# Six weight tiles moved to different offsets modulo 512 bytes

**Profiler page.** One profiled execution on the slowest core, in us unless ns is written; L12 is line 12 of the kernel. 1 busy time (PEld: TensorE's weight loads), 2 busy tenths in 40 slices (PEclk: granted clock), 3 DMA queues, 4 the chain that ended last, 5 costly groups with the idle time before them and its releaser, 6 DMA issues.

```text
span 1301.5 us, 15335 instructions
## 1 busy us (share of the span) xinstructions
PE 1264.1 (97%) x5883; PEld 1003.9 (77%) x5883; DVE 687.3 (53%) x975; ACT 557.3 (43%) x849; POOL 400.8 (31%) x306
## 2 busy tenths in 40 slices
PE   7999999999999999999999998999989999999998
PEld 5777886878888888888888765655667888888886
DVE  4977434352236312211496444476467858668636
ACT  5596325352222212222464433655356355453442
POOL 4434532645555544544564431211400000000000
PEclk9999999999999999999999998999988999999999
DMA  6423121323333333332442231101216251512431
GB/s 178 155 57 95 50 65 49 113 75 113 98 97 97 97 99 96 97 94 85 113 97 76 72 64 49 49 33 33 81 37 205 79 182 33 178 49 65 146 114 65
DMA packets 193775, 118.10 MB, mean 91 GB/s; under 512 B 22740, under 2 KB 182688, under 8 KB 193320
## 3 DMA queue, kind: packets, MB, share of 16 engines
q1 hardware_dynamic: 192600, 114.17, 30.2%
q10 hardware_dynamic: 976, 2.90, 0.6%
q0 software_dynamic: 128, 0.07, 0.0%
HBM read 112.65 MB, written 4.47 MB: 90 GB/s over the span
## 4 chain that ended last, share of the span: by engine, by line
PE 82%; DVE 6%; ACT 3%; issue 1%; POOL 1%; DMA 0%; SPq 0%; DVEq 0%; ACTq 0%
PE bank L2274 14%; PE bank L2275 14%; PE bank L2276 14%; PE bank L1331 4%; PE bank L1333 4%; PE bank L1332 4%; PE aux L1345 3%; PE aux L1344 3%; PE aux L1343 3%; PE aux L1167 1%; PE bank L1227 1%; PE aux L1155 1%; PE aux L1243 1%; PE aux L1169 1%; DVE cc L1753 1%
## 5 line engine op out<-in xcount | busy, mean ns | idle before, releaser
L2234 POOL TENSOR_TENSOR wl<-raw,wh 128x512 fp32r<-128x512 f32 (+1 forms) x282 | 382.5, 1380 | 543.1 <-ACT wh L2647 543.1
L2647 ACT CAST wh<-raw 128x1024 fp32r<-128x1024 f32 (+1 forms) x177 | 183.2, 1039 | 293.9 <-PE bank L2276 239.5
L2274 PE MATMUL bank<-ah,wh 128*128 128x512 f32 x656 | 262.1, 399 | 0.5 <-DVE craw L3057 0.4
L2276 PE MATMUL bank<-al,wh 128*128 128x512 f32 x656 | 256.1, 390 | 0.0
L2275 PE MATMUL bank<-ah,wl 128*128 128x512 f32 x656 | 256.0, 390 | 0.0
L2274 PEld LDWEIGHTS bank<-ah,wh 128*128 128x128 f32 x656 | 123.4, 188 | 31.6 <-issue 6.5
L2276 PEld LDWEIGHTS bank<-al,wh 128*128 128x128 f32 x656 | 123.4, 188 | 26.0
L2275 PEld LDWEIGHTS bank<-ah,wl 128*128 128x128 f32 x656 | 123.5, 188 | 25.8 <-issue 1.2
L998 DVE TENSOR_TENSOR y<-bank,sg 128x512 f32<-128x512 f32 x22 | 15.2, 692 | 156.0 <-PE bank L2276 150.5
L2274 PE MATMUL bank<-yh,wh 128*128 128x512 f32 x240 | 93.5, 389 | 0.0
L2275 PE MATMUL bank<-yh,wl 128*128 128x512 f32 x240 | 93.4, 389 | 0.0
(11 more groups left out here) (468 smaller groups left out, 2225.2 us busy)
## 6 DMA issues: line engine op xcount, KB each, us to landing
raw<-in_w_up SPq DMA_DIRECT2D x54, 512.0 KB, 3.9
raw<-in_w_in SPq DMA_DIRECT2D x39, 512.0 KB, 3.9
raw<-in_w_down SPq DMA_DIRECT2D x24, 512.0 KB, 3.8
raw<-in_w_gate SPq DMA_DIRECT2D x22, 512.0 KB, 3.8
raw<-in_w_out SPq DMA_DIRECT2D x16, 512.0 KB, 3.6
quad_z<-in_w_down SPq DMA_DIRECT2D x12, 512.0 KB, 4.9
raw<-in_ple_gate SPq DMA_DIRECT2D x8, 512.0 KB, 3.8
raw<-in_w_down SPq DMA_DIRECT2D x8, 384.0 KB, 3.4
```

What stands on the lines that cost most here:

```text
L2234: nc.gpsimd.tensor_tensor(wl[pl.slot[b]][:, half], raw[b % RAW][:, half], wh[pl.slot[b]][:, half].bitcast(F32), ALU.subtract).then_inc(wl_ ...
L2274: nc.tensor.matmul(ps, h[:, c:c + P], mh[:, k, :], start=(n == 0), stop=False)
L2276: last = nc.tensor.matmul(ps, h[:, c:c + P], ml[:, k, :], start=False, stop=(n == nk - 1))
L2647: nc.scalar.copy(wh[pl.slot[b]][:, 0:w], raw_of(b)[:, 0:w]).then_inc(wh_ready, 1)
```

**Timings so far.**

| What | Value |
|---|---|
| Time, median of 2 runs | 1301.36 us (1301.33 to 1301.39) |
| Profiled execution, its span | 1301.5 us |
| TensorE matmuls, busy | 1264.1 us, 97% of the span, 5883 instructions |
| TensorE weight loads, busy | 1003.9 us, 77% |
| VectorE, busy | 687.3 us, 53% |
| ScalarE, busy | 557.3 us, 43% |
| GpSimd, busy | 400.8 us, 31% |
| Share of TensorE in the chain that ended last | 82% |

**Task.**

```python
# first block
proj = h @ w_in                       # 1024 x 3080
x = x + mixed @ w_out                 # 1024 x 1024
ff = silu(h @ w_gate) * (h @ w_up)    # 1024 x 2816, twice
x = x + ff @ w_down
gate = sigmoid(x @ ple_gate)
x = x + gate * (p @ ple_proj)
# second block
proj = a @ w_in_2                     # 1024 x 1960
mix = token_mixer(proj) @ w_out_2
y = square(relu(m @ w_up_2)) @ w_down_2   # 1024 x 4096 and back
```

**Change tried.** The tiles were allocated as `wh0, wh1, wh2, wl0, wl1, wl2`, each 4096 bytes a partition and each at the same offset modulo 512. Now they are allocated as `wh0, wl0, wh1, wl1, wh2, wl2`, and they begin 0, 32, 64, 128, 256 and 320 bytes past multiples of 4096 from the first. The tiles behind them move up by 320 bytes as far as the next padding, and by 256 behind it. No instruction is added or removed.

```diff
+PART_STEPS = (0, 32, 64, 128, 256, 320)
...
         raw = [sb(f"raw{i}", [P, WB]) for i in range(RAW)]
-        wh = [sb(f"wh{i}", [P, WB], F32R) for i in range(SPLIT)]
-        wl = [sb(f"wl{i}", [P, WB], F32R) for i in range(SPLIT)]
+        first_part = top[0]
+
+        def stepped(name, n):
+
+            return sb(name, [P, WB], F32R, at=first_part + 4 * WB * n + PART_STEPS[n])
+
+        wh = [stepped(f"wh{i}", 2 * i) for i in range(SPLIT)]
+        wl = [stepped(f"wl{i}", 2 * i + 1) for i in range(SPLIT)]
+        top[0] = first_part + 4 * WB * 2 * SPLIT + PART_STEPS[-1]
         cst = sb("cst", [P, NCST])
```

**Effect.** New time over old: 1.0118, so slower.

The changed kernel takes 1317.05 us (1316.35 to 1317.74, 2 runs) against 1301.36 us before: 15.7 us more, a ratio of 1.0118 with a 95% interval of 1.0098 to 1.0139.

A forecast was written before the change was run, and what follows sets the result against it. The prediction took TensorE to bound the kernel, busy for 1264.1 of 1301.5 us. Its sum was 0 us on 1301.4, so it forecast 1302 us, no change, with a range of 1294 to 1318 us.

The forecast's parts named there:

- the sum of 0 us: Whole kernel: no instruction, transfer or wait added or removed, no address clash seen, so 0 us on 1301.4.
- TensorE bounds the kernel: Where the change acts, TensorE is busy for 1264.1 of 1301.5 us; GpSimd stands idle 543.1 us, leaving room for slower writes.
- the pace of its matmuls: TensorE's stream: one matmul in 226.7 ns, with data in `ah` and `al` or in `yh` and `yl`; only this can move the end.
- a relative step of 256 bytes costs nothing: Weights against data: `ah` at the weights' offset modulo 512, `yh` 256 bytes past it, both at 226.7 ns a matmul.
- smaller steps show nothing: Plain float32 matmuls only: `hsq` with `ones` 96 bytes apart modulo 256, `kf` with `qf` 0 apart, take 592 and 593 ns.
- A clash of reads at like addresses: TensorE's reads: the mechanism the change could work by, not seen; at most 13.4 ns over 5883 matmuls, 79 us to win.
- The strongest way to the other side: Tiles out of step double 13.4 ns a matmul for four of six tiles: adds 53 us, 1354 us; slower by over 2%: 0.13.

**Why the prediction was right about the range and wrong about the sum.**

The forecast was no change, 1302 us within 1294 to 1318; measured were 1317.05 us, 1.2% slower. The time lies within 2% and, barely, within the range, but the sum of 0 us failed. That the range held is luck: no term of the sum stands for the 15.7 us, and the one way named to a slower kernel was put at 1354 us.

The main cause: where a weight tile and a data tile begin at different offsets modulo 256 bytes (32, 64, 96 and 128 bytes apart were seen), float32r matmuls of 512 columns follow each other more slowly. In a stretch without waits a matmul took 231.3 ns instead of 226.6, both at full clock. Over all float32r matmuls of 512 columns with a weight tile that adds up to 18.5 us in the profiled execution. With the steps taken out and the new order kept the kernel took 1301.6 us; from its profiled execution to that of the changed kernel the span grew by 16.1 us, the 18.5 less what went into shorter waits. With all six weight tiles 64 bytes off, a triple (the three matmuls of a product: high by high, low by high, high by low) took 700 ns with the data that stayed and 680 with the data that lay in step, in the same execution. With weights and data moved together by 64 bytes it took 1301.3 us.

- That TensorE bounds the kernel and the pace of its matmuls is what can move the end was right. GpSimd's subtraction of half a block took 1377 ns against 1380 before, a weight load still 188 ns, and the matmuls alone became slower.
- That a relative step of 256 bytes costs nothing was right, and confirmed where a pair's low tile alone lay 256 bytes off, at 680 to 682 ns a triple.
- That smaller steps show nothing, as plain float32 matmuls take the same time in step and out of it, so that the sum is 0: this step failed. It carried rows of plain float32 over to float32r. In the float32 stream that multiplies `hsq` by `ones`, starts lie 428 to 430 ns apart in the kernel before, where the two tiles are 96 bytes apart modulo 256, in the changed one, where they are 32 apart, and in the kernel with the weight pairs at 32, 64 and 128 bytes, where they are in step. So plain float32 shows no price, while a stream of float32r loses 5 to 7 ns a matmul when weights and data are 32 to 128 bytes out of step.
- A clash of reads at like addresses was looked for, and steps as the way out of it. The runs show the reverse: like offsets modulo 256 are the fast case.
- The strongest way to the other side, that tiles out of step add to the 13.4 ns which a matmul takes beyond 512 columns at 2.4 GHz, named what happened. Its size was wrong: it doubled the 13.4 ns for two thirds of 5883 matmuls, 53 us. By the traces 4608 of the 5883 are float32r matmuls of 512 columns with a weight tile, and by the allocation 2340 of those, about half, have weights and data out of step, since the high tile of a pair is read in two matmuls of three. From 325 to 650 us the changed kernel lost 4.7 ns a matmul. The padding in the kernel before, which puts data in step with the weights modulo 256, was a hint of this cost that the sum gave no weight to.

The Trainium skill ("SBUF — State Buffer", section "Door 1: The DMA port swizzle") says that consecutive accesses to one 16-byte line run at full bandwidth and that crossing into a new line costs. All steps here are multiples of 32 bytes and leave every operand's lines as they were, so by that sentence alone the time would not change; the measured 700 ns a triple against 680 is a change, and it goes with offsets modulo 256 bytes.

What stays open is how the price is put together. All weights off by 64 bytes cost 18 to 20 ns a triple, the low weights alone 11 to 15, the low data alone 14; in the last two cases all three matmuls get slower, not only the one whose operands differ. Why plain float32 shows no price was not tried either. That weight loads and data streams get in each other's way in memory is an argument from this, not shown.

**What to carry to other kernels.**

Where TensorE streams float32r matmuls without pause, keep the tiles of weights and of data at one offset modulo 256 bytes; moving both by 64 bytes cost nothing here, and neither did a difference of 256. After any change of the allocation look at the distance between matmul starts in a stretch without waits, and not at whole times alone: with the low data alone out of step, the streams lost 13.5 us and the median grew by 6.2. Compare executions of like granted clock.

**What the runs showed of the hardware that was not expected.**

- The price doesn't grow with the step: 699, 700 and 696 ns a triple for pairs 32, 64 and 128 bytes off the data, against 682 in step.
- One matmul out of step in a triple of three costs more than a third: 11 to 15 ns a triple, where all three cost 18 to 20.
- It makes no difference which of the two is loaded as weights. In the last stage `yhc` and `ylc` are loaded and the tiles `wh` and `wl` stream; there a triple took 694 to 697 ns for pairs 0, 1 and 2, against 680 before.
- The granted clock differs between executions of one kernel by enough to hide nearly half of such a price. With the low data alone moved, three executions at a mean clock of 0.993 to 0.994 took 1307.28 to 1308.56 us and one at 0.989 took 1313.20. From 970 to 1010 us the clock was 0.91 before and 1.00 with the low data alone moved; but it was 0.91 too with the low weight tiles alone stepped, whose stream is slow as well, and 0.96 with the steps taken out, whose stream is as fast as before. So a slower stream isn't shown to be what keeps the clock up.
